# Hybrid decoder trunk on eight cores: a top-k threshold search shared between two engines

**Profile.** The page is one execution under the profiler, slowest core; times in us unless marked ns, Lnnn a source line. Parts: engine busy times, 40 slices in busy tenths (PEclk is TensorE's granted clock), DMA queues, the critical chain, the costliest instruction groups (busy, mean ns, idle before and its releaser), DMA issues.

```text
span 814.5 us, 9139 instructions; the slowest of 8 cores (805.9 to 814.5 us)
## 1 busy us (share of the span) xinstructions
PE 687.5 (84%) x3236; PEld 538.0 (66%) x3236; DVE 498.0 (61%) x956; ACT 360.5 (44%) x634; POOL 352.7 (43%) x273
## 2 busy tenths in 40 slices
PE   3968899899899999865166799869798999999994
PEld 2636666566578888754045567658686888888883
DVE  2688877868989999999979877441531111111114
ACT  2034222316833777655542344652634344344341
POOL 2000110000901666544502443153247688888883
PEclk9998777777879999997578899989999999999998
DMA  9833543153001211104002000043663466565611
GB/s 264 287 103 103 166 133 115 53 155 104 1 1 59 98 52 52 52 0 104 0 1 78 0 1 2 1 143 111 224 207 131 156 193 193 183 202 170 198 48 52
DMA packets 22492, 85.45 MB, mean 105 GB/s; under 512 B 2608, under 2 KB 5040, under 8 KB 19760
## 3 DMA queue, kind: packets, MB, share of 16 engines
q1 hardware_dynamic: 22448, 84.88, 32.8%
HBM read 73.33 MB, written 9.44 MB: 102 GB/s over the span
## 4 chain that ended last, share of the span: by engine, by line
PE 44%; DVE 39%; issue 5%; ACT 5%; POOL 3%; DMA 2%; SPq 1%; DVEq 0%; POOLq 0%; ACTq 0%
PE bank L1454 10%; PE bank L1445 9%; DVE hits_long L1167 9%; PE bank L1447 9%; PE bank L1446 9%; DVE hits_short L1167 5%; PE bank L1434 4%; DMA area_b<-in_x_seq 2%; PE bank L1584 2%; DVE stats L918 2%; DVE cand_i L1180 2%; DVE keep_i L1185 1%; DVE area_d L1199 1%; DVE key_i L1188 1%; POOL rstd L481 1%
## 5 line engine op out<-in xcount | busy, mean ns | idle before, releaser
L1454 PE MATMUL bank<-area_a,area_b 128*128 128x256 f32 x512 | 113.7, 384 | 2.5 <-ACT area_d L730 2.5
L1454 PEld LDWEIGHTS bank<-area_a,area_b 128*128 128x128 f32 x512 | 98.4, 193 | 16.6 <-issue 3.1
L612 POOL TENSOR_TENSOR area_l_parts<-area_b,area_l_parts 128x1024 fp32r<-128x1024 f32 x36 | 85.5, 2400 | 31.7 <-ACT area_l_parts L808 31.7
L612 POOL TENSOR_TENSOR area_l_parts<-area_c,area_l_parts 128x1024 fp32r<-128x1024 f32 x34 | 81.7, 2431 | 21.2 <-ACT area_l_parts L808 21.2
L1454 PE MATMUL bank<-area_d,area_a 128*128 128x320 f32 x256 | 90.6, 520 | 0.0
L1445 PE MATMUL bank<-area_l_parts,keys_parts 128*128 128x512 f32 x208 | 82.9, 398 | 4.0 <-DVE area_l_parts L1303 2.6
L1434 PE MATMUL bank<-ident,area_b 128*128 128x128 f32 x336 | 58.5, 312 | 29.4 <-DVE area_b L933 11.5
L1447 PE MATMUL bank<-area_l_parts,keys_parts 128*128 128x512 f32 x208 | 81.6, 392 | 0.0
L1446 PE MATMUL bank<-area_l_parts,keys_parts 128*128 128x512 f32 x208 | 81.5, 392 | 0.0
L1454 PEld LDWEIGHTS bank<-area_d,area_a 128*128 128x128 f32 x256 | 58.4, 234 | 25.5 <-issue 6.0
L1434 PEld LDWEIGHTS bank<-ident,area_b 128*128 128x128 f32 x336 | 44.0, 158 | 45.8 <-issue 18.2
(11 more groups left out here) (299 smaller groups left out, 1447.4 us busy)
## 6 DMA issues: line engine op xcount, KB each, us to landing
area_b<-in_ffn_w_up SPq DMA_DIRECT2D x22, 512.0 KB, 4.6
area_c<-in_ffn_w_up SPq DMA_DIRECT2D x22, 512.0 KB, 4.1
area_b<-in_x_seq SPq DMA_DIRECT2D x16, 512.0 KB, 7.7
h_spill<-area_a SPq DMA_DIRECT2D x8, 1024.0 KB, 5.9
area_a<-h_spill SPq DMA_DIRECT2D x8, 1024.0 KB, 5.7
area_b<-in_ffn_w_down SPq DMA_DIRECT2D x12, 512.0 KB, 4.0
area_c<-in_ffn_w_down SPq DMA_DIRECT2D x10, 512.0 KB, 3.9
ring<-in_w_out SPq DMA_DIRECT2D x8, 512.0 KB, 5.2
```

The source lines that it names most:

```text
L612: pool.tensor_tensor(low, ring_of(m)[0], high.bitcast(f32), ALU.subtract).then_inc(split_low, 1)
L1454: return pe.matmul(dst, left, right, start=start, stop=stop)
```

**Starting point.**

| what | value |
|---|---|
| time, median of 3 runs | 822.42 us (822.12 to 822.53) |
| profiled execution, its own time | 816.26 us |
| profiled execution, span of its slowest core (core 2) | 814.5 us |
| spans of the eight cores | 805.9 to 814.5 us |
| busy in the span: TensorE, VectorE | 687.5 us (84%), 498.0 us (61%) |
| busy in the span: ScalarE, GpSimd | 360.5 us (44%), 352.7 us (43%) |
| chain that ended last | TensorE 44%, VectorE 39%, issue 5%, ScalarE 5%, GpSimd 3% |

**Computes.**

```python
# RG-LRU, 256 channels, 2048 positions
xc = conv_b
for k in range(RG_CONV):                       # RG_CONV = 4
    xc = xc + conv_w[k] * xpad[:, k:k + L]
r  = sigmoid(blockwise(xc, wa) + ba)
ig = sigmoid(blockwise(xc, wx) + bx)
log_a = -RG_C * r * softplus(-lam)
a = exp(log_a)
bvals = sqrt(-expm1(2.0 * log_a)) * (ig * xc)
h = associative_scan(a, bvals)                 # h = a * h_before + bvals
y_rg = h * gelu(gate)

# sparse attention: top 256 causal keys of each query by the indexer's score
score = einsum('bths,bth->bts', relu(einsum('bthd,bsd->bths', qi, ki)), wi) * idx_scale
score = where(causal, score, -inf)
_, idx = top_k(score, 256)
logits = where(valid, q @ k[idx], -inf)
o = softmax(logits) @ v[idx]
...
h = layer_norm(ALPHA * h + concat(y_s5, y_rg, o) @ w_out)
h = layer_norm(ALPHA * h + swiglu_ffn(h) + sigmoid(h @ ple_w_gate) * (p @ ple_w_proj))
```

**Patch.**

- The short row block's search leaves VectorE. Its float scores are turned into ordered integers, and ScalarE searches the upper 16 bits and then the lower 16: in each of 32 rounds it sums `Sign(score + beta)` over the row, takes the sign of that sum, and steps `beta` by it. The rounds are placed between ScalarE's other work of feature blocks 0 to 6. VectorE joins the halves once (`split_short`).
- VectorE's search is unrolled and works on the long block alone, with one count and two one-column operations for a bit.
- The product of the input gate and the convolution's output is made by one VectorE operation (`join_gate`) between bits. GpSimd made it with two.
- The convolution's taps and the decay's affine step go from ScalarE to GpSimd. Each block's recurrence is spread over three turns of the block loop.
- The 16 products of `gate` move from behind the features to between the indexer's products. The transposes for S5 move from ahead of the features to between them.
- The first two stages of the long block's choice move ahead of the short block's choice. The causal mask is built once at the start and added with the sums.

```diff
-BITS_A_LOOP = 2
-BIT_GROUPS = [(10, (0,)), (4, (1,)), (4, (2,)), (4, (3,)), (4, (4,)), (5, ())]
-LAST_SCANS = (5, 6, 7)
+BITS = 31
+LAST_SCANS = (6, 7)
+HALF_BITS = 16
+ROUNDS_AHEAD = 2
+ROUNDS_AT = [(0, 1, 1), (2, 2, 2), (1, 2, 1), (1, 2, 1), (1, 2, 1), (1, 2, 1), (1, 2, 1)]
+BETWEEN = [(9, 0, None), (14, 1, 0), (15, "halves", None), (18, 2, 1), (22, 3, 2), (26, 4, 3), (31, 5, 4)]
+S5B_PAIR = 2
+GATE_EVERY = 3
...
+            pool.memset(short_mid[:, :], float(WIDTH[0] - 2 * TOPK + 1))
+            pool.memset(short_beta[:, 0:1], 0.5)
+            pool.memset(short_beta[:, HALF_BITS:HALF_BITS + 1], 0.5 - 2.0 ** (HALF_BITS - 1))
+            pool.memset(causal[:, :], 0.0).then_inc(mask_ready, 1)
+            pool.wait_ge(mask_ready, 1)
+            pool.affine_select(out=causal[:, :], in_=causal[:, :], compare_op=ALU.is_ge, fill=NEG, base=PH - 1,
+                               pattern=[[-1, WIDTH[0]]], channel_multiplier=PH).then_inc(mask_ready, 1)
...
-            for r in range(R):
-                pool.wait_ge(idx_summed, sum(1 for i, _, _ in IDX_JOBS if i <= r))
-                last = scores[:, SCORE_AT[r] + WIDTH[r] - WIDTH[0]:SCORE_AT[r] + WIDTH[r]]
-                pool.affine_select(out=last, in_=last, compare_op=ALU.is_ge, fill=NEG, base=PH - 1,
-                                   pattern=[[-1, WIDTH[0]]], channel_multiplier=PH).then_inc(causal_done, 1)
             pool.wait_ge(const_loaded, 16)
             def conv(b):
-                cv = conv_t[b % 2]
-                for k, tap in enumerate((a_ring[b % RGS], b_ring[b % RGS], a_ring[b % RGS])):
-                    n = (RG_CONV - 1) * b + k
-                    pool.wait_ge(taps_done, RG_CONV * b + k + 2)
-                    if k:
-                        pool.wait_ge(conv_done, n)
-                    pool.tensor_tensor(cv, cv, tap, ALU.add).then_inc(conv_done, 1)
+                cv, xr = conv_t[b % 2], xr_t[b % 2]
+                first, second = a_ring[b % RGS], b_ring[b % RGS]
+                def tap(k, dst):
+                    for c in (0, 1):
+                        at, by = xr[:, c, k:k + BLK], conv_w[:, c, k:k + 1]
+                        if k:
+                            ins = pool.tensor_scalar(dst[:, c, :], at, by, 1.0, ALU.mult, ALU.mult)
+                        else:
+                            ins = pool.tensor_scalar(dst[:, c, :], at, by, rgc[:, 0, c:c + 1], ALU.mult, ALU.add)
+                    ins.then_inc(taps_done, 1)
+                pool.wait_ge(feat_taken, 4 * b + 2)
+                if b == 0:
+                    for c in (0, 1):
+                        pool.tensor_tensor(xr[:, c, 3:11], xr[:, c, 3:11], valid8[:, :], ALU.mult).then_inc(xr_masked, 1)
+                    pool.wait_ge(xr_masked, 2)
+                if b >= 2:
+                    pool.wait_ge(gates_ready, 2 * (b - 1))
+                    pool.wait_ge(rg_gated, b - 1)
+                if b >= RGS:
+                    pool.wait_ge(rg_scanned, 3 * (b - RGS + 1))
+                n = (RG_CONV - 1) * b
+                tap(0, cv)
+                tap(1, first)
+                tap(2, second)
+                pool.wait_ge(taps_done, RG_CONV * b + 2)
+                pool.tensor_tensor(cv, cv, first, ALU.add).then_inc(conv_done, 1)
+                pool.wait_ge(conv_done, n + 1)
+                tap(3, first)
+                pool.wait_ge(taps_done, RG_CONV * b + 3)
+                pool.tensor_tensor(cv, cv, second, ALU.add).then_inc(conv_done, 1)
+                pool.wait_ge(conv_done, n + 2)
+                pool.wait_ge(taps_done, RG_CONV * b + 4)
+                pool.tensor_tensor(cv, cv, first, ALU.add).then_inc(conv_done, 1)
...
-            def recur(b):
-                cv, ib, a = conv_t[b % 2], b_ring[b % RGS], a_ring[b % RGS]
-                n = 5 * b + (b > 0)
-                pool.wait_ge(gates_taken, 2 * b + 2)
-                pool.tensor_tensor(ib, ib, cv, ALU.mult).then_inc(rg_pool, 1)
-                pool.wait_ge(rg_pool, n + 1)
-                pool.tensor_tensor(ib, ib, cv, ALU.add).then_inc(rg_pool, 1)
-                pool.wait_ge(rg_act, 6 * b + 5)
-                pool.wait_ge(rg_pool, n + 2)
-                pool.tensor_tensor(cv, cv, ra_t, ALU.mult).then_inc(rg_pool, 1)
-                pool.wait_ge(rg_pool, n + 3)
-                pool.tensor_tensor(cv, cv, ra_t, ALU.add).then_inc(rg_pool, 1)
-                pool.wait_ge(rg_act, 6 * b + 6)
-                pool.tensor_tensor(ib, ib, cv, ALU.mult).then_inc(rg_pool, 1)
+            def decay(b):
+                pool.wait_ge(gates_taken, 2 * b + 1)
+                for c in (0, 1):
+                    pool.tensor_scalar(ra_t[:, c, :], ra_t[:, c, :], rgc[:, 4, c:c + 1], rgc[:, 4, c:c + 1],
+                                       ALU.mult, ALU.add).then_inc(rg_log, 1)
+            def spread_of(b):
+                twice = twice_t[b % 2]
+                pool.wait_ge(rg_act, 3 * b + 3)
+                pool.tensor_tensor(twice, twice, ra_t, ALU.mult).then_inc(rg_pool, 1)
+                pool.wait_ge(rg_pool, 2 * b + 1)
+                pool.tensor_tensor(twice, twice, ra_t, ALU.add).then_inc(rg_pool, 1)
+            def inputs_of(b):
+                ib = b_ring[b % RGS]
+                pool.wait_ge(rg_root, b + 1)
+                pool.wait_ge(rg_gated, b + 1)
+                pool.tensor_tensor(ib, ib, twice_t[b % 2], ALU.mult).then_inc(rg_input, 1)
...
-            pool.wait_ge(feat_taken, 2)
-            for c in (0, 1):
-                pool.tensor_tensor(xr_t[0][:, c, 3:11], xr_t[0][:, c, 3:11], valid8[:, :], ALU.mult
-                                   ).then_inc(xr_masked, 1)
-            for b in range(NB):
-                conv(b)
-                if b:
-                    recur(b - 1)
+                                       ).then_inc(rg_input, 1)
             pool.wait_ge(gate_taken, 2)
             gelu_arg(gate_t, gelu_t, gate_arg)
-            recur(NB - 1)
-            pool.wait_ge(pick_done, 1)
-            pool.affine_select(out=score[0], in_=score[0], compare_op=ALU.is_ge, fill=-BIG, base=PH - 1,
-                               pattern=[[-1, WIDTH[0]]], channel_multiplier=PH).then_inc(bias_ready, 1)
+            for b in range(NB + 2):
+                if b >= 2:
+                    spread_of(b - 2)
+                    inputs_of(b - 2)
+                if 1 <= b <= NB:
+                    decay(b - 1)
+                if b < NB:
+                    conv(b)
...
+            for c in (0, 1):
+                act.wait_ge(gate_ready, c + 1)
+                act.activation(gate_t[:, c, :], bank[4 + c][:, 0:OWN], ACT.Copy).then_inc(gate_taken, 1)
+            rounds_done = [0]
+            def short_rounds(n):
+                for i in range(rounds_done[0], rounds_done[0] + n):
+                    half, j = divmod(i, HALF_BITS)
+                    if i == 0:
+                        act.wait_ge(short_keyed, 2)
+                        act.wait_ge(mask_ready, 2)
+                    if i == HALF_BITS:
+                        act.wait_ge(short_split, 2)
+                    col = slice(i, i + 1)
+                    chain(act.activation(hits[0][:, :], short_low[:, :] if half else half_high, ACT.Sign,
+                                         bias=short_beta[:, col], accum_out=short_sum[:, col]), short_step, 3 * i - half + 1)
+                    chain(act.activation(short_sign[:, col], short_sum[:, col], ACT.Sign, bias=short_mid[:, :]
+                                         ), short_step, 3 * i - half + 2)
+                    if j + 1 < HALF_BITS:
+                        chain(act.activation(short_beta[:, i + 1:i + 2], short_sign[:, col], ACT.Identity,
+                                             scale=-2.0 ** (HALF_BITS - 2 - j), bias=short_beta[:, col]),
+                              short_step, 3 * i - half + 3)
+                    else:
+                        act.activation(short_at[:, half:half + 1], short_sign[:, col], ACT.Identity, scale=-0.5,
+                                       bias=short_beta[:, col]).then_inc(short_halved, 1)
+                    if i + 1 == 2 * HALF_BITS:
+                        act.wait_ge(short_halved, 2)
+                        act.activation(short_cut[:, :], short_at[:, 1:2], ACT.Copy, scale=-1.0).then_inc(short_found, 1)
+                rounds_done[0] += n
...
-            def take_features(b):
+            def s5b_taken(n):
...
+            def xr_taken(b, c):
                 xr = xr_t[b % 2]
-                act.activation(xr[:, :, 0:3], xr_t[(b - 1) % 2][:, :, BLK:BLK + 3] if b else halo[:, :, :], ACT.Copy)
...
-            def taps(b):
-                xr = xr_t[b % 2]
-                if b >= 2:
-                    act.wait_ge(gates_ready, 2 * (b - 1))
-                    act.wait_ge(rg_pool, 5 * (b - 1) + 1)
-                if b >= RGS:
-                    act.wait_ge(rg_scanned, 3 * (b - RGS + 1))
-                dsts = (conv_t[b % 2], a_ring[b % RGS], b_ring[b % RGS], a_ring[b % RGS])
```

(251 more changed lines are left out.)

72 lines of the change are left out of this document (26 added, 46 removed).

**Forecast.** The prediction took VectorE to bound the kernel from first count to short block's choice. Choices about 42 us earlier, with 4 us given back for waits, made 822.4 - 42 + 4 = 784 us, range 768 to 801 us.

**Outcome.** Faster: a run takes 3.5% less time than it did.

The changed kernel takes 793.09 us (median of 4 runs, 792.02 to 794.56) where the kernel before takes 822.27 us: a ratio of 0.9646, with a 95% interval from 0.9628 to 0.9664. The profiled execution took 792.40 us, and its slowest core is core 0.

The account below looks back on a forecast made before the run.

Parts of the forecast that it names:

- VectorE bounds the kernel in the search: From 227.5 to 400.5 us, first count to short block's choice, VectorE binds, busy 23.6 of 25 us.
- The sum for the search: From the first count to the choices: savings less added work make the choices begin about 42 us earlier, near 358 us.
- short counts and their read-outs leave: In VectorE's search: 31 short counts of 1.28 us, 40 us, go, and some 2 us for reading their sums.
- small steps between counts: In VectorE's search: one of four small operations for each bit goes, 31 x 0.4 = 12 us.
- joins and the joining of the halves: Added to VectorE: six gate joins at about 0.7 us, two integer passes and the joining of the halves, some 9 us.
- waits at a join and at the halves: In VectorE's search: 4 us given back for waits, as the rivals' eight blocks end just under VectorE's new end.
- The choice: Before attention: two long-choice stages, some 9 us, move ahead and come off attention's first units, summing to nothing.
- The rivals for the bound: In the search's feature blocks: ScalarE at 15.5 to 17 us and TensorE at about 15.3 us each; no separate chance given.
- the other side: In the search: ScalarE's rounds at 4 us each bring 70 us more, ending at about 830 us; chance of slower 0.05.
- The start: Ahead of the search: the gate's 16 products between the indexer's jobs may delay the start by 3 us.

**Why the prediction was right, and 9 us short in size.**

The forecast was 784 us, between 768 and 801 us; the kernel took 793.1 us where it had taken 822.3 us.

**The main cause.** The kernel gains because VectorE's search is shorter. Search and choice, from VectorE's first count to its first logits of attention, fell from 186.1 us (188.0 us in a second profile) to 157.2 us, by 29 to 31 us. Two savings on VectorE carry it: 31 counts of 1.28 us moved to ScalarE, and the small steps between the counts, which fell from 46.3 us to 19.0 us. The counts were put back alone and left out alone; for the small steps there are only the two timelines. With the short block's counts alone left out, in the old order, search and choice fell by 16.9 us, for the first scan then waited 14 to 19 us for GpSimd. With everything else changed and the counts put back on VectorE, they took 178.8 us, 7 to 9 us less than before, and the kernel took 812.4 us. Attention gave another 5 us, which the new order gives with and without the counts.

**VectorE bounds the kernel in the search.** Right for the kernel before: VectorE was busy 23.6 of 25 us there. The forecast took this to mean that all its saved time but 4 us would show. That was right for the two halves together, and leaving out the counts alone showed why the second half is no side matter: ScalarE and GpSimd passed each block to and fro for 16.0 us, with neither full, hidden behind the counts. Whether it takes all of the new order, or only later scans, no run shows.

**The sum for the search, right in part by luck.** Forecast: 41 us less from the first count to the first choice. Measured, core 2 before and core 0 after: 173.0 us became 130.4 us, 42.6 us less. But the terms were off, and their errors nearly cancel. The measured terms are from one start to the next in VectorE's timeline.

| term of the search | forecast, us | measured, us |
|---|---|---|
| short counts and their read-outs leave | -42 | -38.6 |
| small steps between counts | -12 | -27.3 |
| joins and the joining of the halves (in the forecast with two integer passes, which lie ahead of the first count) | +9 | +10.0 |
| scans and their copies slower | 0 | +4.8 |
| waits at a join and at the halves | +4 | +8.4 |

The forecast had one of the four small steps for a bit go; two went, and of the three with two inputs one was left. Those are the ones that GpSimd stretches (below), and they were the dear ones: 0.43, 0.38 and 0.33 us on average before, beside 0.15 us for the new one with one input. The scans had no term, and they became slower by the same contention.

**The choice, the term that was mis-sized.** The forecast booked 9 us for the long block's first two stages ahead of attention and took them back in full behind. From the first choice to the first logits it was 11.8 us before and 27.4 us after, 15.6 us more. The long stages took 9.6 us. The short block's choice, forecast as unchanged, went from 8.7 us to 13.1 us up to its last small step: its steps with two inputs took 2.17 us, with GpSimd busy 21.5 of 25 us around them, and 1.29 us before, and its scan 3.24 us and not 2.29 us. The scan and the small steps ahead of the logits took the rest. Of the 9 us, attention gave back 5. So the choice cost 6.6 us more and attention gave 4 us less than forecast, against 1.6 us more from the search: 9.0 us, which is what the forecast lacked. That the account closes so well is in part luck too, for single cores differ by 3 us and more.

**The rivals for the bound.** The forecast had ScalarE at 15.5 to 17 us a block and TensorE at 15.3 us, both just under VectorE. They were that close. The changed kernel's blocks came 17.0 us apart in GpSimd's program. With eight columns in place of 1024 in ScalarE's sums VectorE was through with search and choice 13.0 us earlier, but the first probabilities of attention came at most 3.4 us earlier, for TensorE, GpSimd and ScalarE still had the last block's features, convolution and gates to do. Half of the features' products left out brought 4.2 us; 42 us of counts put back cost 21.6 us. So neither ScalarE nor TensorE alone holds the changed kernel's way to attention by more than some 4 us; for VectorE no run took work away. A round took some 2.0 us (1.14 + 0.19 + 0.30 + 0.30 us and small gaps), where the forecast had 1.75 us, far from the 4 us at which the time would have come out on the other side.

**The start.** The forecast gave 3 us for the gate's products between the indexer's jobs. VectorE's sums of the indexer's scores, from the first that adds to an earlier one, went from 29.7 us to between 30.4 and 32.3 us, and the first count, on cores with a like clock of 0.84 or 0.89 in the first 220 us, came 1 to 4 us later. But the clock itself differed: the changed kernel's second profile and the three experiments on it had 0.80 to 0.86 there and a median first count at 229 to 230 us, its first profile had 0.89 to 0.91 and 222 us, and the profiles in the old order had 0.83 to 0.93 and 221 to 224 us. Whether the gate's products bring the lower clock is open, as no run put them back.

**The granted clock, which no term of the forecast had.** In the first profiles the tail of the kernel, with the feed-forward part, had a clock of 0.99 to 1.00 before and 0.90 to 0.96 after, and took 263.7 us and 278.5 us in the median. The runs speak against a price of the change. In a second profile of the changed kernel six of the eight cores had 1.00 there, and with the counts put back, with narrow sums and with half the features all cores had 0.98 to 1.00. The old order with the short counts left out had 0.86 or 0.87 on four cores. And the two profiles of the kernel before are not typical of it: over the whole execution their cores had 0.90 to 0.94, but its timed executions of 818 to 823 us had 0.87 to 0.91, and those of the changed kernel's first measurement 0.89 to 0.91. Of TensorE the Trainium skill says ("TensorE: Matmul & The Clock Gate", "Seeing it yourself", in Part 1) that a peak-current limiter takes a whole die to 13/16 of the clock once three of its cores run dense matmuls, and holds it while the load lasts. By that rule both tails would run at 0.81 throughout. The traces agree with it only in part: 0.81 does stand in the rows, in four windows of 20 us between 400 and 500 us of one core with the narrow sums, but eight cores ran the same dense tail at 0.99 or 1.00 in the kernel before, and cores 0 and 2 of one die differed in the changed one, 0.94 and 1.00.

**How firm the size is.** In a later series the gain was some 16 us (ratio 0.980), less than half of the 38 us forecast, with search and choice again at 157.2 us and the first count 9 us later than in the kernel before. So the stage that the forecast was about repeats, and the rest of the time hangs on the clock of the other stages.

**What to carry to other kernels.**

Before work is taken off a full engine, look for the chain that its work hides: sum one block's steps over the engines that hand it to and fro, and compare that with what the full engine will need, not with their busy time. When engines come into balance, a microsecond taken from any one of them is worth only a part of itself; measure it by putting the work back. When an experiment moves one mark of a stage, look at the next mark too: 13 us at the first logits were at most 3.4 us at the first probabilities. Work that is moved so that it runs beside another engine can be slower there, and a row taken from where it ran alone is then too small. When a sum comes out, compare its terms as well, for here two misses hid each other.

**What the runs showed of the hardware.**

- VectorE's instructions with two tensor inputs stretched beside GpSimd: a step over 1024 columns took 2.17 us and 1.23 to 1.29 us without it, and two scans of 256 columns took 3.37 us against 1.40 us. Steps on one or two columns stretch most, as these of the kernel before on core 2 show, the first with GpSimd idle, the second with GpSimd at work:

```profile
235.48 0.16 DVE L1188 TENSOR_TENSOR key_i<-key_i,keep_i 128x2 int32<-128x2 int32 x1
```

```profile
303.51 1.27 DVE L1188 TENSOR_TENSOR key_i<-key_i,keep_i 128x2 int32<-128x2 int32 x1
```

- VectorE's counts, with one input, kept their 2.34 us beside GpSimd. The Trainium skill has the rule ("GPSIMD Engine Reference", "Specifications"): GpSimd shares its interfaces to SBUF, the memory on the chip, with VectorE, and there is contention with VectorE's instructions that have two inputs there. The trace agrees, with up to 2.4 times the duration for the wide steps.
- The granted clock moved attention by 8 us: in one profile it took 126.2 and 126.4 us from the first probabilities to the output projection on two cores at 0.96, and 133.8 to 136.2 us on six cores at 0.79 or 0.80.
- With half of the features' products left out, TensorE's granted clock in the search was 0.73, lower than with all of them (0.90), though it had less to do; it was busy 35.8 of 50 us there.
